# A two-layer diffusion trunk: the experts' down projection, the router and gate products, the triangular inverse and the token choice rearranged

**Profiler page.** The page is one execution under the profiler, slowest core; times in us unless marked ns, Lnnn a source line. Parts: engine busy times, 40 slices in busy tenths (PEclk is TensorE's granted clock), DMA queues, the critical chain, the costliest instruction groups (busy, mean ns, idle before and its releaser), DMA issues. The chain is left out here.

```text
span 4421.5 us, 56797 instructions
## 1 busy us (share of the span) xinstructions
PE 3990.9 (90%) x22911; PEld 3222.2 (73%) x22911; DVE 1300.1 (29%) x2754; ACT 1032.3 (23%) x2405; POOL 1316.2 (30%) x1080
## 2 busy tenths in 40 slices
PE   7998988989959999999978988988995899999996
PEld 4576675645549999999966675665543899999995
DVE  3366375401241011111026375472025011111012
ACT  2333333201301111111133333331122111111112
POOL 0548357200112222222208357460010222122221
PEclk7999999999979999999969999999997999999998
DMA  6011011014337777777431011111142577777774
GB/s 243 25 46 47 22 39 34 25 49 165 109 135 238 238 260 241 243 255 251 146 85 46 24 39 34 40 44 38 62 152 105 186 258 237 247 257 244 249 239 163
DMA packets 402728, 614.91 MB, mean 139 GB/s; under 512 B 15110, under 2 KB 167916, under 8 KB 402636
## 3 DMA queue, kind: packets, MB, share of 16 engines
q1 hardware_dynamic: 389980, 570.63, 37.8%
q0 software_dynamic: 12672, 43.26, 4.2%
HBM read 561.42 MB, written 53.48 MB: 139 GB/s over the span
## 5 line engine op out<-in xcount | busy, mean ns | idle before, releaser
L905 PE MATMUL ps<-area,ring 128*128 128x160 f32 x8192 | 1133.3, 300 | 27.4 <-DMA ring<-in_w_up_dram 27.4
L905 PEld LDWEIGHTS ps<-area,ring 128*128 128x128 f32 x8192 | 1118.9, 191 | 40.2 <-issue 39.1
L573 PE MATMUL ps<-ring 128*128 128x512 f32 (+1 forms) x1920 | 709.6, 530 | 31.9 <-DMA ring<-in_w_in_dram 22.5
L573 PEld LDWEIGHTS ps<-ring 128*128 128x128 f32 x1920 | 367.9, 193 | 365.6 <-issue 350.9
L938 PE MATMUL ps<-area,ring 128*128 128x160 f32 x4096 | 597.2, 300 | 0.0
L938 PEld LDWEIGHTS ps<-area,ring 128*128 128x128 f32 x4096 | 562.8, 190 | 4.2
L536 PE MATMUL ps<-cst,area 128*128 128x128 f32 (+3 forms) x2188 | 330.4, 286 | 193.1 <-DVE area L1444 77.1
L1609 POOL DMA_INDIRECT xres<-area,curi x64 | 95.6, 1493 | 1174.3 <-DVE area L1486 1164.6
L536 PEld LDWEIGHTS ps<-cst,area 128*128 128x128 f32 (+3 forms) x2188 | 255.8, 148 | 242.6 <-issue 81.8
L1480 DVE TENSOR_TENSOR area<-ps,area 128x160 f32<-128x160 f32 x256 | 83.1, 325 | 1051.1 <-ACT area L1136 1051.1
L1136 ACT ACTIVATE area<-ps 128x160 f32<-128x160 f32 x256 | 77.8, 304 | 1027.6 <-PE ps L905 1027.6
(11 more groups left out here) (237 smaller groups left out, 4435.9 us busy)
## 6 DMA issues: line engine op xcount, KB each, us to landing
ring<-in_w_gate_dram SPq DMA_DIRECT2D x64, 2048.0 KB, 7.8
ring<-in_w_up_dram SPq DMA_DIRECT2D x64, 2048.0 KB, 12.7
ring<-in_w_down_dram SPq DMA_DIRECT2D x64, 2048.0 KB, 8.7
ring<-in_w_ada_dram SPq DMA_DIRECT2D x64, 512.0 KB, 3.8
area<-xres SPq DMA_DIRECT2D x50, 512.0 KB, 4.2
ring<-in_w_in_dram SPq DMA_DIRECT2D x48, 512.0 KB, 6.1
area<-in_w_ada_dram SPq DMA_DIRECT2D x32, 512.0 KB, 13.7
xres<-area SPq DMA_DIRECT2D x28, 512.0 KB, 2.6
```

The lines of the kernel that those rows point to most:

```text
L573: last = mm(dst[:, a:b], hw[:, j, k, :], hT[:, k, a:b], start=(k == 0), stop=(k == KT - 1))
L905: last = mm(ps[:, at:at + CAP], slot(2 * half + i)[:, k, P * (m % 4):P * (m % 4) + P], xeT[b][:, k, :], start=(k == 0), stop=(k == KT - 1))
```

**Old kernel.**

- time, median of 3: 4424.92 us (4420.19 to 4425.79)
- the profiled execution: 4423.44 us, span 4421.5 us
- granted clock, mean: 0.952
- PE busy: 3990.9 us, 90%
- PEld busy: 3222.2 us, 73%
- DVE busy: 1300.1 us, 29%
- ACT busy: 1032.3 us, 23%
- POOL busy: 1316.2 us, 30%
- DMA: 614.91 MB, 139 GB/s over the span

**Computes.**

```python
def trunk_layer(x, cond, s0, ...):
    h = rms_norm(x, norm1_w) * (1 + sc1) + sh1
    mix, s_fin = parallel_mixers(h, s0, ...)      # gated DeltaNet, short conv, Fourier mixing
    x = x + g1 * mix                              # mix ends in an output projection, y @ w_out
    h = rms_norm(x, norm2_w) * (1 + sc2) + sh2
    x = x + g2 * expert_choice_ffn(h, w_router, w_gate, w_up, w_down)

def chunk_gated_delta(q, k, v, g, beta, s0):      # 4 heads, two directions
    amat = lmat + eye                             # unit lower triangular, per chunk
    sol = triangular_solve(amat, rhs)
    ...                                           # scan over the chunks

def expert_choice_ffn(h, w_router, w_gate, w_up, w_down):     # latents and context apart
    aff = softmax(t @ w_router)
    top_w, top_i = top_k(aff.T, cap)              # 16 experts; cap 128 latents, 32 context tokens
    xe = t[top_i]
    hid = silu(xe @ w_gate[e]) * (xe @ w_up[e])
    ye = (hid @ w_down[e]) * top_w
    out = zeros_like(t).at[top_i].add(ye)
```

**Modification.**

- Down product: for the 128 latents `hid` is the stationary operand and 512 columns of `w_down` move, so the result lies token by token and is not transposed back. The 32 context tokens use a 32-column stationary operand; four matmuls per `k`, one for each quarter of the output columns, write to partitions 0-31, 32-63, 64-95 and 96-127 of one bank. The context rows are gathered and scattered as four quarter rows of 256 columns per token. The scale by the modulation `g2` moves into the eviction on DVE, through rows made once per layer.
- Router and gate products: the small weight (padded to 32 columns) is stationary, the tokens move; the eight `k` fall in turn on four groups of 32 partitions, and a product with a 0/1 matrix sums the groups.
- Inverse: the two predicated copies of a merge become one, `merge_d` reads the product back from PSUM in place of its SBUF copy, and ACT's copy no longer waits for that merge.
- Output projection and choice: the router work is put between parts of the projections, the lists of the latents go to DVE during the last projection, and twelve of sixteen rounds run on 48 lists before the context's lists join for the last four.

```diff
-                        for k in range(KT):
-                            mm(ps[:, 7 * BANK + 16 * u:7 * BANK + 16 * u + 16], hT[:, k, P * u:P * u + P], w16[:, k, :],
-                               start=(k == 0), stop=(k == KT - 1))
+                        if t in GATE_TILES:
...
+                            for k in range(KT):
+                                j = k % 4
+                                last = mm(GATE_ROWS[g][32 * j:32 * j + 32, 0:b - a], w16[:, k, :], hT[:, k, a:b],
+                                          start=(k < 4), stop=(k >= 4))
+                            last.then_inc(gate_rows_ps, 1)
+                pe.wait_ge(gate_rows_sb, 3)
+                for u in range(T):
+                    mm(ps[:, 7 * BANK + 16 * u:7 * BANK + 16 * u + 16], gate_rows[:, P * u:P * u + P], quarter_sum,
+                       start=True, stop=True)
...
+                def router(u):
...
+                    for k in range(KT):
+                        j = k % 4
+                        last = mm(ps[32 * j:32 * j + 32, 6 * BANK:6 * BANK + P], wr[:, k, :], h2T[u % 2][:, k, :],
+                                  start=(k < 4), stop=(k >= 4))
+                    last.then_inc(logit_rows_ps, 1)
...
+                for i in range(T):
                     if i >= 2:
+                        pe.wait_ge(mix_gated, i - 1)
+                    mix_part(i, 0, range(2))
+                    if i >= 2:
+                        router_sum(i - 2)
+                    mix_part(i, 0, range(2, 5))
+                    if i == LT + 1:
+                        pe.wait_ge(mix_gated, LT + 1)
+                        pe.wait_ge(aff_ready, LT)
+                        for j in range(4):
+                            last = transposes(ps[0:48, P * j:P * j + P], affs[:, j, 0:48])
+                        last.then_inc(aff_rows_ps, 1)
+                    mix_part(i, 0, range(5, KT))
+                    mix_part(i, 1, range(4))
+                    if i >= 1:
+                        turn_x2(i - 1)
+                    mix_part(i, 1, range(4, KT)).then_inc(mix_ps, 1)
+                    if i >= 1:
+                        router(i - 1)
...
                         gather_T(1 - b)
                         pe.wait_ge(E["hid_sb"], KT)
-                        def back(m):
...
-                            for k in range(KT):
-                                last = mm(ps[:, at:at + CAP], slot(4 + half)[:, k, P * (m % 4):P * (m % 4) + P],
-                                          hid[:, k, :], start=(k == 0), stop=(k == KT - 1))
...
+                        for half in range(2):
+                            arrived(4 + half)
+                            at = (6 + half) * BANK
                             for k in range(KT):
+                                last = mm(ps[:, at:at + BANK], hid[:, k, 0:CAPL], slot(4 + half)[:, k, :],
+                                          start=(k == 0), stop=(k == KT - 1))
+                        last.then_inc(E["ye_ps"], 1)
+                        for k in range(KT):
+                            for j in range(QUARTERS):
+                                at = QW * (j % 2)
+                                last = mm(ps[CAPC * j:CAPC * j + CAPC, 3 * BANK:3 * BANK + QW], hid[:, k, CAPL:CAP],
+                                          slot(4 + j // 2)[:, k, at:at + QW], start=(k == 0), stop=(k == KT - 1))
+                        last.then_inc(E["ye_ps"], 1)
...
                     def merge_u(i, s, g, a, b):
                         dve.wait_ge(u_ps, 3 * i + g + 1)
-                        for h in range(2):
-                            last = v.copy_predicated(part(U[:, a:b, h], s, h), part(over(partner[i], b - a), s, h),
-                                                     part(chunks(PROD[g])[:, 0:b - a], s, h))
-                        last.then_inc(u_merged, 1)
+                        v.copy_predicated(both_ways(U, a, b, s), over(partner[i], b - a),
+                                          blocks(chunks(PROD[g])[:, 0:b - a], s)).then_inc(u_merged, 1)
                     def merge_d(i, s, g, a, b):
-                        src = RS
                         if i:
                             dve.wait_ge(back_sb, 3 * (i - 1) + g + 1)
+                            src = chunks(BACK[g])[:, 0:b - a]
...
+                dve.wait_ge(aff_rows_ps, 1)
+                step(v.tensor_copy(work[0:48], ps[0:48, 0:LHALF]))
+                for r in range(4):
+                    top_eight(r, 48)
+                gate_mix(T - 1)
+                top_eight(4, 48)
...
+                for r in range(12, 16):
+                    top_eight(r, LISTS)
...
+                        v.scalar_tensor_tensor(out=yeL[b], in0=ps[:, 6 * BANK:8 * BANK], scalar=cur[:, b, 0:1],
+                                               in1=g1b[:, 0, :], op0=ALU.mult, op1=ALU.mult).then_inc(E["ye_sb"], 1)
```

More of the change, by code:

```diff
@@ L174, in trunk @@
         PAB = [ps[:, 0:N], ps[:, 4 * BANK:4 * BANK + N]]
+        GATE_TILES = [b // P for a, b in SPANS]
+        GATE_ROWS = [ps[:, bank * BANK:(bank + 1) * BANK] for bank in (0, 1, 6)]
         FILL = [ps[:, 3 * BANK:4 * BANK], ps[:, 7 * BANK:8 * BANK]]
@@ L333, in trunk @@
         xres_t = xres.rearrange("(t p) d -> t p d", p=P)
+        xres_q, xnorm_q = (x.rearrange("n (j c) -> (n j) c", j=QUARTERS) for x in (xres, xnorm))
         xnorm_t = xnorm.rearrange("(t p) d -> t p d", p=P)
@@ L825, in _ @@
                 yT3 = yT.rearrange("p (k n) -> p k n", k=KT)
[L827 to L831, removed]
-                            for k in range(KT):
[L833 to L847, removed]
-                    if i >= 2:
[L849 to L857, removed]
@@ new lines, in mix_part, with turn_x2 @@
+                def mix_part(i, half, ks):
+                    at = (2 * (i % 2) + half) * BANK
+                    for k in ks:
+                        w = wo_end if (half, k) == (1, KT - 1) else wo[half][:, k, :]
+                        last = mm(ps[:, at:at + 512], yT3[:, k, P * i:P * i + P], w, start=(k == 0), stop=(k == KT - 1))
+                    return last
+                def turn_x2(u):
+                    pe.wait_ge(x2_normed, u + 1)
+                    if u >= 1:
+                        pe.wait_ge(h2_dve, h2_by_dve(u - 1))
+                        pe.wait_ge(h2_act, h2_by_act(u - 1))
+                    for k in range(KT):
+                        last = transposes(ps[:, 4 * BANK + P * k:4 * BANK + P * k + P], xn[u % 2][:, P * k:P * k + P])
+                    last.then_inc(x2T_ps, 1)
@@ L859, in _ @@
+                router_sum(T - 2)
+                turn_x2(T - 1)
+                router(T - 1)
+                router_sum(T - 1)
                 pe.wait_ge(aff_ready, T)
-                for j in range(4):
-                    last = transposes(ps[0:LISTS, 7 * BANK + P * j:7 * BANK + P * j + P], affs[:, j])
+                for j in range(CT):
+                    last = transposes(ps[0:LISTS, BANK + P * j:BANK + P * j + P], affs[:, j])
                 last.then_inc(aff_rows_ps, 1)
+                pe.wait_ge(diag2_ready, 2)
@@ L864, in _ @@
+                for k in range(KT):
+                    mm(ps[:, 2 * BANK + P * k:2 * BANK + P * k + P], ones, diag2[0][:, k], start=True, stop=True)
+                for j in range(QUARTERS):
+                    last = mm(ps[CAPC * j:CAPC * j + CAPC, 4 * BANK:4 * BANK + QW], ones[:, 0:CAPC],
+                              diag2[1][:, 2 * j:2 * j + 2].rearrange("p k n -> p (k n)"), start=True, stop=True)
+                last.then_inc(g2_ps, 1)
                 pe.wait_ge(lists_ready, 1)
@@ L877, in gather_T @@
                         transposes(ps[:, P * k:P * k + P], xeL[b][:, P * k:P * k + P])
-                    for k in range(KT):
-                        last = transposes(ps[:, 2 * BANK + CAPC * k:2 * BANK + CAPC * k + CAPC],
-                                          xeC[b][:, P * k:P * k + P])
+                    for half in range(2):
+                        last = transposes(ps[:, 2 * BANK + P * half:2 * BANK + P * half + P],
+                                          xeC[b][:, P * half:P * half + P])
                     last.then_inc(E["xe_ps"], 1)
@@ L946, in _ @@
+                        last.then_inc(E["ye_ps"], 1)
                         pe.wait_ge(E["ada_sum"], 2)
-                        pe.wait_ge(E["ye_ch"], 2 * KT - 2)
+                        pe.wait_ge(epoch[1 - b]["xe_sb"], 10)
                         for i in range(2):
-                            last = mm(ps[:, 6 * BANK + i:6 * BANK + i + 1], ada_moe[2][:, 2 * b + i, :], ones[:, 0:1],
+                            last = mm(ps[:, 2 * BANK + 256 + i:2 * BANK + 257 + i], ada_moe[2][:, 2 * b + i, :], ones[:, 0:1],
@@ L984, in _ @@
                               bias=mod[:, SH1 + k, s:s + 1]).then_inc(hT_act, 1)
+                for g, (a, b) in enumerate(SPANS):
+                    act.wait_ge(gate_rows_ps, g + 1)
```

(122 more changed lines are left out.)

186 lines of the change are left out of this document (78 added, 108 removed).

**Effect.** The edit saved 6.1% of the run time.

The changed kernel takes 4154.85 us (median of 4, 4151.31 to 4157.8) against 4422.56 us before: a ratio of 0.9394, 95% interval 0.9378 to 0.941, 268 us less. The profiled execution took 4156.51 us, its span is 4154.7 us.

A forecast was written before the change was run, and what follows sets the result against it. TensorE was taken to set the pace in the expert loops, half the span. Experts -120, inverse -60, choice -25 and gates -30 us summed to -235 us, giving 4190 us, range 4100 to 4340 us.

The forecast's parts named there:

- Gates: DeltaNet gates: 67.3 us of thin matmuls become wide ones, the waits on VectorE keep half: -30 us.
- Experts: Expert loops, down product with transposes back: 23.1 becomes 19.3 us per expert, 32 x -3.8 = -120 us.
- side by side in four groups of 32 columns: Context's down product: 64 records mostly side by side, about 5 us with overheads, against 14.0 us one after the other.
- with almost no wait: Expert loops: TensorE sets the pace, gate and up products run almost without wait; no gain was listed for them.
- Choice: Token choice: twelve of sixteen search rounds move beside the last projections, 12 us per layer, -25 us.
- gain only part: 12 us per layer: Token choice: the twelve moved rounds, three steps of 0.69 us each, gain only part, 12 us per layer.
- Inverse: Matrix inverse: TensorE waits 59.4 + 32.8 us for the two merges; about 60 us of it freed.
- reading PSUM in one instruction per group should free about 60 us: Merges of the matrix inverse: this reading cuts TensorE's waits of 59.4 + 32.8 us by about 60 us.
- The other side: Context's four column groups run one after the other: down takes 28.4 us, +170 us, about 4480 us; slower given 0.12.

**Why the prediction held, and what its terms hid.**

The forecast was 4190 us, 235 us faster; it came to 4155 us, 268 us faster. The direction and the main mechanism were right: TensorE set the pace, and TensorE's work and waits were cut. The terms were less good than their sum. Gates came close; experts came near, but a third of their gain came from a wait that the forecast left out; the choice gave more than twice its term, and the inverse half. That the total was only 33 us off is in part luck, for the 29 us that the inverse fell short cancelled as much of what the others gave beyond the forecast.

**Experts, forecast -120 us, measured about -149 us: the main cause.** The step that the context's product runs side by side in four groups of 32 columns held, and the forecast hung on it. With only the order of its 64 matmul records changed, so that neighbours share a group, the kernel took 4404.94 us, 250 us more. The product costs 3.6 us per expert; 5 were forecast. The costs before were mis-sized: the forecast had 23.1 us for the transposed down product with the transposes, and 19.3 after; measured from the down product to the end of an expert, with the transposes of gathered tokens, it was 21.9 and 19.2, so 2.8 us were gained and not 3.8. The reason is that durations were added up for work that overlaps: a pair of transposes back lasts 0.38 us but costs 0.22 us from start to start.

What the forecast missed altogether lies in gate and up, 1.6 us per expert. TensorE waited there twice for its own products before it gave weight slots back, and the change gave that to ScalarE, which its description leaves out. With this wait put back alone the kernel took 4201.55 us, +47 us. The profile had the wait in sight, but under "DMA ring<-in_w_up_dram" (27.4 us) and "remote" (18.5 us), and the forecast took gate and up to run "with almost no wait", naming rows that do not hold that line. The old down product held two such waits as well, after its fourth and eighth block: 0.45 us from start to start where 0.14 is usual in the trace before, 2 x 0.31 or about 0.6 of the 2.8 us. Its row shows no idle time for them; no run isolates them.

**Choice, forecast -25 us, measured -60 us.** The step that was mis-sized is "gain only part: 12 us per layer"; the stretch gave 30. With the early start taken out alone the kernel took 4206.05 us, +51 us, so the early start explains most of it; the rest is the rearranged projections and router, seen in the traces only. Twelve rounds of three steps of 0.69 us are 25 us, and the forecast let half of that count, without a reason. The measure is where the search starts against the last projection: 22.0 us after it before, 9.0 us ahead of it now, 31 us, of which the work put between the rounds takes back only 4 (the search lasts 38.7 in place of 34.6 us from first to last round). VectorE was the chain in this stretch, and TensorE idle.

**Inverse, forecast -60 us, measured -31 us.** The step "reading PSUM in one instruction per group should free about 60 us" was right for the later levels: they shortened from 42.5 to 35.6 us per head, 55 us over eight heads. But the first level grew from 10.4 to 14.9 us, +36 us, while the stretch ahead of it gave only 17, and the stretch behind the inverse took 5 us more. At the first level the second merge still copies from SBUF and was put behind the first merges, and the one-copy form of the first merges is slower (5.77 against 3.06 us for three groups). The forecast said nothing of the first level. With the old order alone the kernel took 4135.99 us, with two copies per merge alone 4136.06 us: both 19 us faster than the changed kernel, so these two parts of the change cost time.

What shortened the later levels goes with the second merge: there it took VectorE 251 us before and 90 in the changed kernel. Neither of the two reasons in the forecast is needed for that by itself. From PSUM in two copies it took 93 us. From SBUF in one copy it took 162 us, and the kernel 4163.27 us, 8 us more, within the intervals. So VectorE's merges seem to have been long enough before to set the pace, and in each variant short enough not to; that two parts undone together would bring the old length back was not tried. One more part stayed in all variants: the change stores the two directions of the inverse one behind the other, no longer side by side for each chunk. Two copies from PSUM took the same either way (526 and 529 ns for four chunks); for copies from SBUF its share is open. Also open is 7 to 9 of the 19 us of the two faster variants: their inverse explains 10 to 12. In their traces the rest lies in the stretch behind the scan's start, which neither edits: 806.2 and 804.8 us over the eight heads in place of 814.9, in steps (70.3, 72.0 and 73.6 us for a head).

**Gates, forecast -30 us, measured about -26 us.** The products fell from 67.3 to 16.4 us plus 4.8 us for the sums of the groups, 46 us less, and the waits of the transposes there for VectorE grew from 42.6 to 59.7 us, 17 us, as the forecast had it in kind. This is read from the traces; no run isolates it.

**The other side, about 4480 us if the four groups run one after the other.** They do not; made to, the kernel took 4404.94 us. The bound was too high by 75 us, in the main because a record costs 179 ns there and not 219 and because gate and up gained too.

**What to carry to other kernels.**

A wait of TensorE for its own results before it releases a buffer cost 0.74 us each time here; let the consumer release it, and look for such waits under the name of whatever semaphore came next in the profile. When work is moved off a chain, measure the gain by where the chain's next piece starts, not by the work moved; when work on VectorE is reordered, look at the first pass of a loop by itself, for its sources and patterns may differ from all the others. A product with a 32-column stationary operand is worth splitting over four groups of 32 output partitions, with neighbouring matmuls in different groups.

**What the runs showed of the hardware.**

- Four matmuls of 32 columns to four groups of partitions: 3.59 us for 64 records of 256 columns; the same records with neighbours in one group: 11.43 us.
- A wait of TensorE for its own last product: 0.88 us from start to start where 0.14 is usual, 0.74 us lost each time, 46.7 us over 64 times in the run that puts it back.
- A predicated copy on VectorE was on average faster from PSUM than from SBUF: 0.88 against 1.30 us for 128x512 float32, over levels two to six. One copy over both directions took no longer than two at the later levels (2.97 against 3.04 us for three groups at the second, 1.70 against 1.82 at the third), but at the first, where runs are one element long, 5.77 against 3.04 us.
- A search step takes nearly the same for 48 lists as for 80: 0.68 and 0.69 us for the maxima of 512 columns.
